# Broadcasting four decay rows over the partitions by matmul instead of through DRAM

## The diff under test

Store, broadcast loads and `neg_m_all` are gone. VectorE now writes `neg_m` as a high part and a remainder, and copies a 4x4 identity, `head_row`. A new side job `decay_rows` stands ahead of each head's `qk_b` jobs: two matmuls with four contracted rows, whose stationary operand is the column of the identity for that head, repeated over 128 columns, put the row on all partitions of a bank of the ring `tr`. ScalarE's exponential reads that bank in place of `neg_m_all`. ScalarE waits for the job at the first tile of each head; the bank's next user waits until the head's decay blocks have been cut.

```diff
--- before.py
+++ after.py
@@ -126,6 +126,7 @@
 
     for h in range(B_HEADS):
         p = first["av"] + 4 * h
+        put(p, "decay_rows", h)
         put(p, "qk_b", h, 0)
         put(p + 1, "qk_b", h, 1)
         put(p + 2, "qk_b", h, 2)
@@ -157,7 +158,7 @@
 
 
 RING_OF = {"small_tok": "tr", "ik_chan": "tr", "gate_rows": "tr", "gate_cols": "tr", "stage_chan": "tr",
-           "probs_chan": "tr", "out_a_chan": "tr", "out_b_chan": "tr",
+           "decay_rows": "tr", "probs_chan": "tr", "out_a_chan": "tr", "out_b_chan": "tr",
            "score": "q", "qk_b": "q", "qk_a": "q", "pv_b": "o", "pv_a": "o"}
 
 
@@ -274,6 +275,7 @@
         gate_t = const("gate_t", [P, TILES, B_HEADS])
         gate_l = const("gate_l", [P, TILES, 2 * B_HEADS])
         one_col = const("one_col", [P, 1])
+        head_row = const("head_row", [B_HEADS, B_HEADS], F32R)
         eps_col = const("eps_col", [P, 2])
         gate_tok = const("gate_tok", [P, 2, TILES, B_HEADS])
         en_m = const("en_m", [P, TILES, B_HEADS])
@@ -290,9 +292,8 @@
         out_ms = const("out_ms", [P, TILES])
         out_rstd = const("out_rstd", [P, TILES])
 
-        neg_m = at("neg_m", [B_HEADS, SEQ], F32, z_negm)
-        neg_m_d = nc.dram_tensor("neg_m_d", (B_HEADS, SEQ), F32).ap()
-        neg_m_all = at("neg_m_all", [P, B_HEADS, SEQ], F32, z_h + 4096)
+        neg_m_hi = at("neg_m_hi", [B_HEADS, SEQ], F32R, z_negm)
+        neg_m_lo = at("neg_m_lo", [B_HEADS, SEQ], F32R, z_a + 16384)
 
         ik_hi = at("ik_hi", [P, SEQ], F32R, z_a + 10240)
         ik_lo = at("ik_lo", [P, SEQ], F32R, z_a + 12288)
@@ -396,9 +397,6 @@
         gate_ln = sem("gate_ln")
         gate_logs = sem("gate_logs")
         rows_ready = sem("rows_ready")
-        neg_m_made = sem("neg_m_made")
-        neg_m_kept = sem("neg_m_kept")
-        neg_m_spread = sem("neg_m_spread")
         gate_tok_made = sem("gate_tok_made")
         en_made = sem("en_made")
         rotated = sem("rotated")
@@ -528,6 +526,8 @@
                     eng.wait_ge(part_lo_made, 2 * part_unit(job) + 2)
             elif kind == "score":
                 eng.wait_ge(relu_made, job[1] + 1)
+            elif kind == "decay_rows":
+                eng.wait_ge(decay_cut, (job[1] + 1) * TILES)
             elif kind == "qk_b":
                 eng.wait_ge(sp_made, job[1] * TILES + job[2] + 1)
             elif kind == "pv_b":
@@ -663,15 +663,6 @@
                     sp.dma_start(gate_bias[:, B_HEADS:2 * B_HEADS], b_fgate.partition_broadcast(P)).then_inc(late_in, 16)
                     sp.dma_start(conv_b_col[:, :], conv_b).then_inc(late_in, 16)
                     sp.dma_start(conv_w_col[:, :, :], conv_w).then_inc(late_in, 16)
-                if n == group_slot("ak"):
-
-                    sp.wait_ge(neg_m_made, 1)
-                    sp.dma_start(neg_m_d, neg_m[:, :]).then_inc(neg_m_kept, 16)
-                if n == group_slot("ak") + 1:
-
-                    sp.wait_ge(neg_m_kept, 16)
-                    for h in range(B_HEADS):
-                        sp.dma_start(neg_m_all[:, h, :], neg_m_d[h].partition_broadcast(P)).then_inc(neg_m_spread, 16)
                 if n == group_slot("bo"):
 
                     sp.wait_ge(relu_used, len(SCORES))
@@ -845,11 +836,12 @@
 
                     h, j = job[1:]
                     e = h * TILES + j
-                    if e == 0:
-                        act.wait_ge(neg_m_spread, 16 * B_HEADS)
+                    rows = ("decay_rows", h)
+                    if j == 0:
+                        wait_full(act, rows)
                     if e >= 2:
                         act.wait_ge(sp_made, e - 1)
-                    act.activation(decay[:, e % 2, 0:SEQ - j * P], neg_m_all[:, h, j * P:SEQ], ACT.Exp,
+                    act.activation(decay[:, e % 2, 0:SEQ - j * P], bank_of(rows)[:, j * P:SEQ], ACT.Exp,
                                    bias=gate_tok[:, 0, j, h:h + 1]).then_inc(decay_made, 1)
                 elif kind == "pv_b":
                     h, i = job[1:]
@@ -1086,8 +1078,10 @@
                     .then_inc(rows_read, 1)
                 dve.wait_ge(rows_read, 2)
                 link(dve.tensor_tensor_scan(nm_row[:, :], a_row[:, :], a_row[:, :], 0.0, ALU.max, ALU.max))
-                dve.tensor_scalar(neg_m[:, :], nm_row[:, :], -1.0, None, ALU.mult).then_inc(neg_m_made, 1)
-                dve.wait_ge(neg_m_made, 1)
+                link(dve.tensor_scalar(neg_m_hi[:, :], nm_row[:, :], -1.0, None, ALU.mult))
+                link(dve.scalar_tensor_tensor(out=neg_m_lo[:, :], in0=nm_row[:, :], scalar=-1.0,
+                                              in1=neg_m_hi[:, :].bitcast(F32), op0=ALU.mult, op1=ALU.subtract))
+                dve.tensor_copy(head_row[:, :], ident[0:B_HEADS, 0:B_HEADS])
 
                 dve.scalar_tensor_tensor(out=nm_row[:, :], in0=nm_row[:, :], scalar=-1.0, in1=f_row[:, :],
                                          op0=ALU.mult, op1=ALU.subtract).then_inc(rows_ready, 1)
@@ -1429,6 +1423,11 @@
                     queries = iq_parts[:, h % 2, h // 2, (i - 1) * P:i * P]
                     pe.matmul(bank[:, 0:w], queries, ik_hi[:, 0:w], start=True, stop=False)
                     ins = pe.matmul(bank[:, 0:w], queries, ik_lo[:, 0:w], start=False, stop=True)
+                elif kind == "decay_rows":
+                    h = job[1]
+                    one_head = head_row[:, h:h + 1].to_broadcast([B_HEADS, P])
+                    pe.matmul(bank[:, :], one_head, neg_m_hi[:, :], start=True, stop=False)
+                    ins = pe.matmul(bank[:, :], one_head, neg_m_lo[:, :], start=False, stop=True)
                 elif kind == "qk_b":
                     h, j = job[1:]
                     if j == 0:
```

## What the kernel has to compute

```python
log_i = (b_i + b_igate[l]).transpose(0, 2, 1)                 # 4 heads x 512
log_f = jax.nn.log_sigmoid(b_f + b_fgate[l]).transpose(0, 2, 1)
...
D = jnp.where(causal, b[..., :, None] - b[..., None, :] + li[..., None, :], -jnp.inf)
m_t = jnp.maximum(m_inter, jnp.max(D, axis=-1))
P = jnp.exp(D - m_t[..., None])
s_qk = jnp.einsum('bhtd,bhsd->bhts', qc, kc) * P
num = w_inter * (q C) + jnp.einsum('bhts,bhse->bhte', s_qk, vc)
h = num / jnp.maximum(jnp.abs(den), jnp.exp(-m_t))[..., None]
...
x = x + merged @ w_out[l];  return rmsnorm(x, final_norm_g)
```

## Where the time went without the edit

| | |
|---|---|
| median of 3 runs | 523.32 us |
| profiled execution, its own time | 523.32 us |
| its span | 521.6 us |
| granted TensorE clock, mean | 0.994 |
| PE busy | 501.7 us (96%) |
| PE weight loads busy (beside the matmuls) | 418.9 us (80%) |
| DVE (VectorE) busy | 266.9 us (51%) |
| ACT (ScalarE) busy | 241.1 us (46%) |
| POOL (GpSimd) busy | 196.0 us (38%) |
| chain that ended last | PE 87%, ACT 4%, DVE 3%, issue 2%, POOL 2%, DMA 1% |

### Profiler output for the unedited kernel

How to read it: one execution, slowest core, us unless ns; L and a number is a source line. 1 busy time by engine, 2 the same in 40 slices (tenths; PEclk the granted TensorE clock), 3 DMA queues, 4 the chain that set the end, 5 groups by cost and what they waited for, 6 DMA issues and landing times.

```text
span 521.6 us, 6712 instructions
## 1 busy us (share of the span) xinstructions
PE 501.7 (96%) x2480; PEld 418.9 (80%) x2480; DVE 266.9 (51%) x577; ACT 241.1 (46%) x422; POOL 196.0 (38%) x112
## 2 busy tenths in 40 slices
PE   3999999999999999998989999999999999999995
PEld 3688888888888877886878888888888888887885
DVE  3675777877999925419756686321110111125333
ACT  7856755655444245346675655153313333152322
POOL 0775231423444443245322222154346643473000
PEclk9999999999999999999999999999999999999998
DMA  8653431222233341122113031140344327443112
GB/s 280 173 155 121 148 93 40 82 82 82 80 86 117 103 120 41 41 82 73 50 40 79 3 82 41 40 121 24 99 121 122 80 64 220 122 128 153 42 40 82
DMA packets 44841, 48.94 MB, mean 94 GB/s; under 512 B 4996, under 2 KB 29700, under 8 KB 44808
## 3 DMA queue, kind: packets, MB, share of 16 engines
q1 hardware_dynamic: 43944, 47.39, 30.8%
q10 hardware_dynamic: 864, 1.12, 0.6%
HBM read 46.40 MB, written 2.11 MB: 93 GB/s over the span
## 4 chain that ended last, share of the span: by engine, by line
PE 87%; ACT 4%; DVE 3%; issue 2%; POOL 2%; DMA 1%; POOLq 0%; ACTq 0%; DVEq 0%
PE pj L1368 21%; PE pj L1370 21%; PE pj L1369 21%; PE ob L1472 3%; PE tr L1466 2%; PE ob L1446 2%; PE qb L1436 2%; PE qb L1431 2%; PE qb L1430 2%; POOL w_lo L501 2%; PE ob L1370 1%; PE ob L1368 1%; PE qb L1370 1%; PE qb L1368 1%; PE ob L1369 1%
## 5 line engine op out<-in xcount | busy, mean ns | idle before, releaser
L501 POOL TENSOR_TENSOR w_lo<-w_raw,w_hi 128x1024 fp32r<-128x1024 f32 x71 | 171.0, 2419 | 171.0 <-ACT w_hi L794 171.0
L1368 PE MATMUL pj<-w_hi,h_hi 128*128 128x512 f32 x272 | 113.1, 416 | 0.0
L1370 PE MATMUL pj<-w_hi,h_lo 128*128 128x512 f32 x272 | 107.0, 393 | 0.0
L1369 PE MATMUL pj<-w_lo,h_hi 128*128 128x512 f32 x272 | 107.0, 393 | 0.0
L1368 PE MATMUL pj<-h_hi,w_hi 128*128 128x512 f32 (+1 forms) x200 | 78.2, 391 | 1.7 <-DVE h_lo L1025 1.7
L794 ACT ACTIVATE w_hi<-w_raw 128x1024 fp32r<-128x1024 f32 (+1 forms) x74 | 75.7, 1046 | 8.7 <-DMA w_raw<-in_w_out 6.1
L1370 PE MATMUL pj<-h_hi,w_lo 128*128 128x512 f32 (+1 forms) x200 | 77.9, 389 | 0.0
L1369 PE MATMUL pj<-h_lo,w_hi 128*128 128x512 f32 (+1 forms) x200 | 77.8, 389 | 0.0
L1370 PEld LDWEIGHTS pj<-w_hi,h_lo 128*128 128x128 f32 x272 | 51.3, 189 | 11.5
L1368 PEld LDWEIGHTS pj<-w_hi,h_hi 128*128 128x128 f32 x272 | 51.3, 189 | 9.6 <-issue 1.0
L1369 PEld LDWEIGHTS pj<-w_lo,h_hi 128*128 128x128 f32 x272 | 51.5, 189 | 9.4 <-issue 1.0
(11 more groups left out here) (192 smaller groups left out, 829.6 us busy)
## 6 DMA issues: line engine op xcount, KB each, us to landing
w_raw<-in_w_in SPq DMA_DIRECT2D x60, 512.0 KB, 3.6
w_raw<-in_w_out SPq DMA_DIRECT2D x5, 512.0 KB, 3.6
x_tok<-in_x SPq DMA_DIRECT2D x4, 512.0 KB, 5.1
w_raw<-in_w_branch_a SPq DMA_DIRECT2D x8, 256.0 KB, 3.0
w_raw<-in_w_branch_b SPq DMA_DIRECT2D x8, 256.0 KB, 3.3
x_again<-in_x SPq DMA_DIRECT2D x1, 2048.0 KB, 8.5
w_late<-in_w_out SPq DMA_DIRECT2D x3, 512.0 KB, 6.5
neg_m_all<-neg_m_d SPq DMA_DIRECT2D x4, 256.0 KB, 4.6
```

The source lines that it names most:

```text
L501: eng.tensor_tensor(lo[:, 0:m], raw_slot(n)[:, 0:m], hi[:, 0:m].bitcast(F32), ALU.subtract).then_inc(lo_by_dve if n in DVE_SLOTS else lo_b ...
L1368: pe.matmul(bank, a_hi, b_hi, start=first, stop=False)
L1369: pe.matmul(bank, a_hi, b_lo, start=False, stop=False)
L1370: return pe.matmul(bank, a_lo, b_hi, start=False, stop=last)
```

## Timing with the edit

Slower: a run takes 0.64% more time than it did.

The changed kernel takes 527.02 us (median of 4 runs, 526.5 to 527.47) against 523.38 us of the kernel before beside it: ratio 1.0064, 95% interval 1.0052 to 1.0077. It is slower, by 3.6 us, where 2.0 us were forecast.

The account below looks back on a forecast made before the run. The prediction took the kernel to be bound by TensorE where the change acts. It summed 523.32 us before, 1.82 us for four matmul pairs and 0.2 us for operand changes to 525.3 us, range 524.1 to 526.7.

Parts of the forecast that it names:

- TensorE as the limit: PE is busy 42.00 of 42.00 us from 187 to 229 us, so whatever enters its stream pushes the end back.
- The price of a pair: Four pairs of 128x512 matmuls added to TensorE's stream, 0.455 us each like the score pairs, make 1.82 us.
- changes between operand kinds: Allowance in TensorE's stream on top of the four pairs: 0.2 us in all, a guess.
- Nothing gained from the removed store and broadcast loads: Four 256 KB loads land near 58 us, their first reader runs after 191.1 us; removing them and the store returns nothing.
- No wait in the chain of head 0: Matmuls, exponential, POOL's cut and VectorE's product should finish before TensorE's third query-key product at 193.70 us; no wait expected.
- VectorE's extra row work hidden: A second row operation (0.68 us) and tiny copy, about 1.1 us more, stay hidden before TensorE's transpose at 45.46 us.
- Idle time after 229 us: Idle 1.4, then 3.1 us up to 290 us follows chains from TensorE's own results, so it moves along, absorbing nothing.
- the way to 522.5 us: Strongest opposing case: waits near 265 and 287 us close up as ScalarE and VectorE get 2 us more; faster 0.07.
- The outcome "slower": Whole kernel: the changed kernel takes longer than before, at 525.3 us; chance 0.80.
- the range: Whole kernel: predicted time between 524.1 and 526.7 us, around 525.3 us.

## Looking back

### Why the prediction went wrong

The changed kernel took 3.6 us more than the kernel before, and 3.4 us more where both ran at the same mean clock. The main cause is the change of matmul shape in the middle of a full TensorE stream. The broadcast matmul contracts 4 rows, its neighbours 128. Going from 128 rows to 4 and back, TensorE did not load the next weights under the running matmul: at the first head the weight loader idled 0.35 us on the way in and 0.36 us on the way out, and at every head the pair of matmuls took 0.84 to 0.85 us out of the stream instead of the 0.455 us of a pair of full shape. Four pairs make 3.4 us, the difference measured at like clock. With the operands padded by zeros to 128 rows the gaps were gone, a pair took 0.47 us, and the stretch that holds the four pairs was 1.9 us longer than before instead of 3.3 us. The total then lay 0.24% above the kernel before instead of 0.55% on the same chip, but only 1.5 of these 2.3 us are the stretch; 0.8 us are an earlier start in that profile. With each pair issued twice the extra stayed at two gaps per head, and the second pair added 0.46 us. By the Trainium skill ("TensorEngine Tiling (Array Packing)", Key Properties), "Changing tiling mode (not just tile) drains the TensorE", and 32-row tiles are such a mode; the gaps at both borders, and only there, agree with it. That four contracted rows are run in that mode is not shown by any row here.

- TensorE as the limit, so that whatever is added moves the end: right. The pairs added to the old kernel with no reader cost as much as the whole change, 0.60%.
- The price of a pair, 0.455 us taken from score pairs of the same output width, plus 0.2 us in all for changes between operand kinds: this is the step that failed. It holds for equal contracted rows (0.47 us with padding). The term was 1.82 + 0.2 us, the second part a guess, and measured 3.4 us. The output shape of the two kinds is the same, and only it was compared. The trace of before had a hint: four-row transposes at 45.4 us, whose first weight load stands behind an idle time of 0.36 us with no engine as its cause:

```profile
45.39 0.32 PEld L1412 LDWEIGHTS tr<-ident,a_row 4*128 4x128 f32 x4 [0.36 <-issue]
```

- Nothing gained from the removed store and broadcast loads: right. The DMA share from 50 to 60 us fell from 0.50 to 0.19 and PE was busy 10.00 of 10.00 us either way; with the transfers kept beside the matmuls the time was the same (1.006 against 1.0055).
- No wait in the chain of head 0 (matmuls, exponential, cut, product): right. The second broadcast matmul starts at 191.06 us and lasts 0.38 us, while ScalarE loads its table from 191.03 to 192.31 us; the exponential starts at 192.32 us, right behind the load, so the new dependence is hidden. PE's list of waits has no new one.
- VectorE's extra row work hidden: right; it has 0.8 us more busy time and PE no new wait on it.
- Idle time after 229 us moves along and absorbs nothing: right for the waits (from 250 to 290 us 3.1 us before, 3.2 us after), so the way to 522.5 us by waits that close up did not come. The clock after them differs between executions: where it dropped, to 0.83 from 270 to 280 us, the stretch was 1.6 us longer. Executions of one kernel at the lower mean clock took about 0.9 us more in all, and how many of these a median holds can explain why the first comparison gave 3.6 us and a second measurement of both kernels 2.8 us. It doesn't explain the miss.
- The outcome "slower" was forecast and came; the range, up to 526.7 us, ended 0.3 us below the measured 527.02 us because nothing in it allowed for the shape.

### What to carry to other kernels

A matmul put into a full TensorE stream is priced by the distance between the projection matmuls on either side of a like insertion, and like means the same contracted rows as the neighbours, not only the same output. If a small operand must go through TensorE there, pad its rows to the neighbours' shape with zeros (0.47 instead of 0.85 us a pair here), or group the small ones so that the two borders are paid once (four in a row had two gaps here; the pairs of different heads side by side were not run). And a transfer that lands 130 us ahead of its reader costs nothing; moving it to the engine that is busy all the time does.

### What was not expected of the hardware

- Changing between 128 and 4 contracted rows cost about 0.2 us of the stream per border ((0.85 - 0.455) / 2), while four-row matmuls in a row kept the distance of full ones (starts at 190.43, 190.65, 190.88 us).
- Executions of one kernel differ by about 0.9 us with the mean granted clock: the changed kernel took 526.50 us in the median of 13 executions at 0.997 to 1.000 and 527.4 us in that of 6 at 0.994 or 0.995.
- Both kernels with more or wider side matmuls (padded rows, pairs twice) had a second group of times 2 us above the first, 4 of 12 and 3 of 6 runs. With padded rows the mean clock of both groups is nearly the same (0.996 or 0.997 against 0.997 or 0.998). No profile caught the second group, and its cause is open.
